# Embedding loaded and projected in the second quad, and half of a down unit loaded early in its place

## What was changed

- p and `w_ple_proj` are no longer loaded before and during attention, but by GpSimd's queue after the first quad's scatter, into `x_sb` and `pool_area`; transposes, products and copies out stand in the second quad, behind its up products and ahead of its down products, in two PSUM banks used in turn.
- The two result areas (`v_area`, first half of `hT`) take experts 0 and 1 of the first quad's last down unit (unit 11), loaded ahead of the routing's end; its ring slot then receives only the other two experts (1 MB).
- Pieces 0 and 1 of early unit 2 are issued after the last attention product, piece 3 by GpSimd; ScalarE's squares go to another dump area.
- In the routing waits TensorE runs fillers (128 x 128 products of the identity) instead of the embedding's products: 6, 5, 32 and 4.

```diff
+HALF_EARLY, HALF = 11, 2
...
+        half_early_place = [v_area[:, :], hT[:, 0:4, :].rearrange("p c t -> p (c t)")]
...
-        w_ple_sb = bias_area[:, :].rearrange("p (c n) -> p c n", c=2)
+        w_ple_sb = pool_area[:, 768:2816].rearrange("p (c n) -> p c n", c=2)
...
-        pT = attn_area[:, 1536:2048].rearrange("p (c t) -> p c t", c=2)
-        p_sb = h_sb[:, 0, 512:1024].rearrange("p (t n) -> p t n", t=TILES)
+        pT = x_sb[:, 0, 512:1024].rearrange("p (c t) -> p c t", c=2)
+        p_sb = x_sb[:, 0, 0:512].rearrange("p (t n) -> p t n", t=TILES)
+        square_dump = bias_area[:, 0:512]
...
+        def load_half_early(queue, e):
+
+            queue.dma_start(half_early_place[e], w_down[0, HALF_EARLY % 4][:, e, :]).then_inc(half_early_in, 16)
...
# SyncE, load_step
-                    if comes_by_part(stage, q, kind):
+                    if stage == "first" and u == HALF_EARLY:
+                        sp.dma_start(expert_unit(position % RING)[:, HALF:, :], w_down[quad0 + q, part][:, HALF:, :]
+                                     ).then_inc(arrived[position % RING], 16)
+                    elif comes_by_part(stage, q, kind):
...
# SyncE, main order
+            sp.wait_ge(attn_ps, HEADS // 2)
+            load_early(sp, 1, (0, 1), second_early_in)
+            load_half_early(sp, 0)
             for t in range(TILES):
                 sp.wait_ge(summed, 2 * t + 2)
                 load_early(sp, 2, (t,), third_early_in_sp)
-            sp.wait_ge(squared, squares(1, 1) + 2)
-            load_early(sp, 1, (0,), second_early_in)
             sp.wait_ge(logitsT_ps, 1)
             load_early(sp, 1, (2,), second_early_in)
-            sp.wait_ge(ple_ps, 2 * TILES)
-            load_early(sp, 1, (1, 3), second_early_in)
+            load_half_early(sp, 1)
             load_step(0, 0, slot_in, ring_free, 0, in_ring[RING:], "first")
...
# ScalarE: pT's copy and the four ple copies leave the routing stage
+            def embedded_out():
+
+                act.wait_ge(pT_ps, 1)
+                act.copy(pT, psum[:, 6, :].rearrange("p (c t) -> p c t", c=2)).then_inc(pT_sb, 1)
+                for t in range(TILES):
+                    for half in range(2):
+                        act.wait_ge(ple_ps, 2 * t + half + 1)
+                        act.copy(ple[t][:, 512 * half:512 * half + 512], psum[:, 6 + half, :]).then_inc(ple_sb, 1)
...
# GpSimd
-            pool.dma_start(p_sb, p_dram).then_inc(p_in, 16)
...
             load_early(pool, 0, (2, 3), first_early_in)
-            pool.dma_start(w_ple_sb, w_ple).then_inc(w_ple_in, 16)
+            load_early(pool, 1, (3,), second_early_in_pool)
             load_early(pool, 2, (2, 3), third_early_in)

             pool.wait_ge(main_s["scattered"], 2)
             pool.dma_start(g_final_row, a["g_final"].rearrange("(o n) -> o n", o=1)).then_inc(gain_row_in, 16)
+            pool.dma_start(p_sb, p_dram).then_inc(p_in, 16)
+            pool.dma_start(w_ple_sb, w_ple).then_inc(w_ple_in, 16)
...
# TensorE, routing: the transposes of p go, and
-            embed(0, 0, 0)
+            stay_warm(0, 6)
...
-            embed(0, 0, 1)
+            stay_warm(0, 5)
...
-            embed(0, 1, 0)
-            embed(0, 1, 1)
-            embed(1, 0, 0)
-            embed(1, 0, 1)
-            embed(1, 1, 0)
+            stay_warm(0, 32)
...
-            embed(1, 1, 1)
+            stay_warm(0, 4)
+
+            def embed():
+
+                pe.wait_ge(p_in, 16)
+                for c in range(2):
+                    for t in range(TILES):
+                        last = pe.transpose(psum[:, 6, SEQ * c + P * t:SEQ * c + P * t + P],
+                                            p_sb[:, t, c * P:(c + 1) * P], ident)
+                last.then_inc(pT_ps, 1)
+                pe.wait_ge(pT_sb, 1)
+                pe.wait_ge(w_ple_in, 16)
+                for t in range(TILES):
+                    for half in range(2):
+                        if t:
+                            pe.wait_ge(ple_sb, half + 1)
+                        for c in range(2):
+                            last = pe.matmul(psum[:, 6 + half, :], pT[:, c, t * P:(t + 1) * P],
+                                             w_ple_sb[:, c, 512 * half:512 * half + 512], start=(c == 0), stop=(c == 1))
+                        last.then_inc(ple_ps, 1)
+                pe.wait_ge(ple_sb, 2 * TILES)
...
# TensorE, unit_in
+                    if first_quad and u == HALF_EARLY:
+                        pe.wait_ge(half_early_in, 16 * HALF)
+                        return [[(half_early_place[e] if e < HALF else expert_unit(position % RING)[:, e, :]
+                                  )[:, lo:lo + 512] for lo in (0, 512)] for e in range(QUAD)]
...
# TensorE, second quad, behind the gain's broadcast
                         pe.wait_ge(gain_ready, 1)
+                        embed()
```

More of the change, by code:

```diff
@@ L233, in layer_kernel @@
                  "scattered")
-        first_early_in, second_early_in, third_early_in, third_early_in_sp = map(
-            sem, ("first_early_in", "second_early_in", "third_early_in", "third_early_in_sp"))
+        first_early_in, second_early_in, second_early_in_pool, third_early_in, third_early_in_sp, half_early_in = map(
+            sem, ("first_early_in", "second_early_in", "second_early_in_pool", "third_early_in", "third_early_in_sp",
+                  "half_early_in"))
         w_in_u, w_in_qk, w_in_v = map(sem, ("w_in_first_u", "w_in_first_qk", "w_in_first_v"))
@@ L432, in square @@
                 column = sum_column(which, t, part)
-                act.activation(scratch[:, 0:source.shape[1]], source, ACT.Square,
+                act.activation(square_dump if which == 1 else scratch[:, 0:source.shape[1]], source, ACT.Square,
                                accum_out=sum_sq[:, column:column + 1]).then_inc(squared, 1)
@@ L522, in _ @@
             load_table(ACT.Exp)
-            ple_out(0, 0)
-            ple_out(0, 1)
-            ple_out(1, 0)
             act.wait_ge(exp_in, 2)
@@ L531, in _ @@
             load_table(ACT.Silu)
-            ple_out(1, 1)
             def moe_step(step, s, first_quad=False, quads=QUADS_PER_STEP):
@@ L544, in moe_step @@
                                  ).then_inc(gain_ready, 1)
+                        embedded_out()
                     act.wait_ge(s["hidT_ps"], n + 1)
@@ L794, in _ @@
                 scaled(h + 1)
-            dve.wait_ge(pT_ps, 1)
             for t in range(TILES):
@@ L1046, in turn, with stay_warm @@
                         last.then_inc(turned_ps, 1)
-            def stay_warm(bank, n, what=filler):
+            def stay_warm(bank, n, what=ident):
                 for _ in range(n):
@@ L1054, in _ @@
             pe.wait_ge(filler_ready, 1)
-            stay_warm(7, 9)
+            stay_warm(7, 9, filler)
             pe.wait_ge(ident_in, 16)
@@ L1199, in _ @@
             mix(2, 0, False, False)
[L1201 to L1207, removed]
             pe.wait_ge(attnT_sb, 4)
@@ L1213, in _ @@
             for t in range(TILES):
-                if t:
-                    pe.wait_ge(pT_sb, 1)
-                    pe.wait_ge(attnT_sb, 4)
                 turn(1, t, h_sb)
[L1218 to L1225, removed]
-            embed(0, 0, 0)
+            stay_warm(0, 6)
             pe.wait_ge(router_ready, 5 + GROUPS)
@@ L1277, in unit_in @@
                         which = EARLY.index(u)
-                        for arrived_early, n_parts in (((first_early_in, 4),), ((second_early_in, 4),),
+                        for arrived_early, n_parts in (((first_early_in, 4),), ((second_early_in, 3), (second_early_in_pool, 1)),
                                                        ((third_early_in, 3), (third_early_in_sp, 2)))[which]:
@@ L1384, in moe_step @@
                     last.then_inc(s["down_ps"], 1)
-                    if first_quad and q == 0:
-                        pe.wait_ge(ple_sb, 2 * TILES)
                     pe.wait_ge(s["down_act"], n + 1)
```

## What the kernel has to compute

```python
h = rms_norm(x, g_mix);  z = h @ w_in                      # q, k, v, u
x = x + concat(attention(q, k, v), pool_mixer(u)) @ w_out
x = x + hier_moe(rms_norm(x, g_ffn))                       # 32 SwiGLU experts, two of them for each token
x = x + (p @ w_ple_proj) * sigmoid(rms_norm(x, g_ple) @ w_ple_gate)
out = rms_norm(x, g_final)
# SEQ 256, D_MODEL 1024, D_EXPERT 512; p is 256 x 256, w_ple_proj 256 x 1024; all float32
```

## Baseline

| | |
|---|---|
| median of 3 runs | 585.72 us (585.49 to 586.59) |
| profiled execution, its own time | 585.7 us |
| span of the profiled execution | 583.6 us |
| TensorE busy | 440.1 us (75%) |
| VectorE busy | 85.4 us (15%) |
| ScalarE busy | 74.4 us (13%) |
| GpSimd busy | 21.3 us (4%) |
| moved by DMA | 223.75 MB, mean 383 GB/s over the span |
| chain that ended last | DMA 48%, PE 45% |

### Profiler output for the unedited kernel

How to read it: one execution, slowest core, us unless ns; L and a number is a source line. 1 busy time by engine, 2 the same in 40 slices (tenths; PEclk the granted TensorE clock), 3 DMA queues, 4 the chain that set the end, 5 groups by cost and what they waited for, 6 DMA issues and landing times.

```text
span 583.6 us, 6436 instructions
## 1 busy us (share of the span) xinstructions
PE 440.1 (75%) x2711; PEld 217.7 (37%) x2711; DVE 85.4 (15%) x245; ACT 74.4 (13%) x197; POOL 21.3 (4%) x42
## 2 busy tenths in 40 slices
PE   9999999998946864487448754875475596778993
PEld 8886544542512331123112411231124141444551
DVE  2005341520100110011001000100013010011116
ACT  4001142620001000000000000000000000021116
POOL 0108001000000000000000000000000000000000
PEclk9999999999967886878787778777886887899998
DMA  8999959789999999999999999999999999999941
GB/s 318 407 311 354 414 218 357 286 298 411 431 424 428 428 428 429 427 427 426 431 427 429 427 428 428 430 430 428 427 427 427 426 428 428 376 360 361 361 163 72
DMA packets 43225, 223.75 MB, mean 383 GB/s; under 512 B 4432, under 2 KB 21504, under 8 KB 32576
## 3 DMA queue, kind: packets, MB, share of 16 engines
q1 hardware_dynamic: 41472, 217.80, 91.9%
q0 software_dynamic: 1568, 5.52, 2.6%
q10 hardware_dynamic: 160, 0.07, 0.0%
HBM read 222.32 MB, written 1.06 MB: 383 GB/s over the span
## 4 chain that ended last, share of the span: by engine, by line
DMA 48%; PE 45%; SPq 2%; issue 2%; DVE 1%; ACT 1%; DVEq 0%; ACTq 0%
DMA ring<-in_w_down 20%; DMA ring<-in_w_up 19%; PE psum L1312 11%; DMA ring<-in_w_gate 9%; PE psum L1072 7%; PE psum L1292 5%; PE psum L1127 5%; PE psum L1437 3%; PE psum L1076 2%; PE psum L1265 2%; PE psum L1051 1%; PE psum L1392 1%; SPq L369 1%; PE psum L1220 1%; PE psum L1489 1%
## 5 line engine op out<-in xcount | busy, mean ns | idle before, releaser
L1312 PE MATMUL psum<-ring,bias_area 128*32 128x512 f32 x896 | 127.9, 727 | 93.6 <-DMA ring<-in_w_down 41.3
L1312 PEld LDWEIGHTS psum<-ring,bias_area 128*32 128x32 f32 x896 | 33.3, 129 | 168.9 <-issue 168.0
L1072 PE MATMUL psum<-hT,ring 128*128 128x256 f32 x192 | 42.1, 380 | 0.0
L1265 PEld LDWEIGHTS psum<-pool_area,h_sb 128*128 128x128 f32 x256 | 34.8, 216 | 19.1 <-issue 17.7
L1265 PE MATMUL psum<-pool_area,h_sb 128*128 128x128 f32 x256 | 36.5, 303 | 6.8 <-issue 6.2
L1437 PE MATMUL psum<-ring,bias_area 128*32 128x512 f32 x256 | 33.0, 674 | 10.4 <-DMA ring<-in_w_up 6.3
L1072 PEld LDWEIGHTS psum<-hT,ring 128*128 128x128 f32 x192 | 36.3, 190 | 5.4 <-issue 0.4
L1489 PE MATMUL psum<-ring,bias_area 128*128 128x512 f32 (+1 forms) x80 | 30.6, 517 | 0.4 <-ACT bias_area L575 0.4
L1127 PE MATMUL psum<-ring,hT 128*128 128x512 f32 x64 | 29.5, 599 | 0.0
L1392 PE MATMUL psum<-qk_area,pool_area 128*128 128x512 f32 x48 | 22.0, 601 | 5.4 <-DVE qk_area L928 5.4
L1292 PE MATMUL psum<-ring,bias_area 128*32 128x512 f32 x208 | 24.1, 595 | 0.7 <-ACT bias_area L546 0.7
(11 more groups left out here) (199 smaller groups left out, 319.7 us busy)
## 6 DMA issues: line engine op xcount, KB each, us to landing
ring<-in_w_down SPq DMA_DIRECT2D x32, 2048.0 KB, 17.8
ring<-in_w_gate SPq DMA_DIRECT2D x31, 2048.0 KB, 18.9
ring<-in_w_up SPq DMA_DIRECT2D x30, 2048.0 KB, 19.4
ring<-in_w_in SPq DMA_DIRECT2D x3, 2048.0 KB, 18.2
ring<-in_w_out SPq DMA_DIRECT2D x2, 2048.0 KB, 10.0
ring<-in_w_ple_gate SPq DMA_DIRECT2D x4, 1024.0 KB, 14.4
x_sb<-in_x SPq DMA_DIRECT2D x2, 512.0 KB, 4.4
ring<-in_w_in SPq DMA_DIRECT2D x1, 1024.0 KB, 8.8
```

The source lines that it names most:

```text
L1072: return pe.matmul(psum[:, chunk_bank[m], half:half + SEQ], w[c // 2][:, c % 2, P * m:P * m + P], hT[:, c, :], start=(c == 0 and m % 2 == ...
L1265: last = pe.matmul(psum[:, bank, P * (c % 4):P * (c % 4) + P], eighths(h_sb, t, c), select[:, t, :, :], start=(t == 0), stop=(t == 1))
L1312: last = pe.matmul(psum[SLOTS * e:SLOTS * e + SLOTS, bank, :], lhsT[:, SLOTS * e:SLOTS * e + SLOTS], slots[e][:, lo:lo + 512], start=start ...
```

## Timing with the edit

The kernel now needs 1.1% more time.

The changed kernel took 592.09 us (median of 4, 591.74 to 592.32), the kernel before it 585.61 us beside it (585.35 to 586.59). The ratio is 1.0107, with a 95% interval of 1.009 to 1.0125: 6.5 us slower, where 2.0 us were forecast, and outside the range given.

A forecast was written before the change was run, and what follows sets the result against it. Behind the first quad the full DMA queue was taken to set the end, by its bytes and by when it fills. 3.1 us for bytes less 1.1 us for earlier slots gave 2.0 us slower, 587.7 us, range 586.0 to 589.0.

The forecast's parts named there:

- The bytes: Second quad, under the full DMA queue: 1.31 MB more (embedding's weights and p) at 428 GB/s, costing 3.1 us.
- The halved load: Down unit 11's ring load, before the queue fills: gains almost nothing by itself, the next load being issued only at 126.69 us.
- TensorE's chain: Up to the first quad's gate products: transposes (0.44 us) go, shorter fillers save about 0.6 us; slots free about 1.0 us earlier.
- the sum of 2.0 us: Whole kernel: 3.1 us for added bytes less 1.1 us gained by earlier slots, so 2.0 us slower.
- step from 1.0 us to a gain of 1.1 us: Load behind the half: slots about 1.0 us earlier let it flow from 127.3 instead of 128.4 us, gaining 1.1 us.
- The embedding's products in the second quad: TensorE in the second quad: the embedding's own products fall into a wait for weights and cost nothing.

## Review

### Why the prediction was wrong

**The main cause.** The change made the kernel 6.5 us slower (592.1 against 585.6 us), and two parts account for it: fillers on TensorE that ran past the wait for VectorE's choice of the experts, and 1.31 MB moved under a full DMA queue. Cutting the largest group of fillers in the router's wait from 32 to 16 took 2.9 us off the changed kernel (592.1 to 589.2 us). Leaving out the loads of p and `w_ple_proj` in the second quad took 3.6 us off (592.1 to 588.5 us). The two make 6.5 us together, though no run had both out at once. Both end in the same place: from about 125 us before and 132 us after the change, until about 475 us, the DMA queue is full, at 428 GB/s for most of it, and it ends later when it fills later or has more to carry.

**The bytes: right.** The prediction said that 1.31 MB of embedding more under a full queue would cost 3.1 us. The queue ran at 428 GB/s before and after, and without the two loads the span of the profiled execution shrank by 3.3 us, 0.2 us of it already there at the first returned slot, that is, when the first load behind the eight that fill the ring is issued (the medians: by 3.6 us).

**The halved load: right.** It was said to gain almost nothing, as the next load waits for a slot and not for the queue. With the unit loaded whole again the time was 592.07 against 592.09 us. The queue simply worked at 422 and 397 GB/s in the four us in which it otherwise showed 211 and 160. With short fillers the same step made 0.7 us (589.0 against 588.3 us, with ranges that overlap), where 1 MB under a full queue is 2.5 us.

**TensorE's chain: wrong, and this is the step that failed.** The prediction had the chain up to the first quad's gate products shorten by 1.0 us: 0.44 us for transposes that go, and about 0.6 us where two products of 1.06 and 0.94 us become shorter fillers. The 0.6 us were worked out from no row, and the largest group, 32 fillers in place of five products, stood in the sum at nothing. A filler took 0.226 us. None of the groups was shorter than what it replaced: 5 fillers took 1.31 us for the product's 1.06, 4 took 0.97 us for 0.94, and 32 took 7.22 us for 4.37. When the 32 began, the chain stood at 111.50 us against 111.45 us before, so nothing of the transposes' 0.44 us was left; the 32 added 2.85 us. VectorE was ready at about 115.4 us; the products that follow started at 118.55 us. All first-quad slots came back 2.9 us later instead of 1.0 us earlier, an error of 3.9 us. With it the sum of 2.0 us becomes 5.9, of the 6.5 measured. (The prediction's step from 1.0 us to a gain of 1.1 us is a slip of 0.1 us: 128.4 less 1.0 is 127.4 and not 127.3.)

The evidence was at hand before: the five products in this place, of 512 columns, took 4.37 us, 0.87 us each. A quarter of the columns makes an estimate of 0.22 us, and 32 of them 7 us against the 4 us in which VectorE worked. The transposes are a poor measure for it: one of 128 columns is one record of 0.11 us, where a plain float32 product is two.

The Trainium skill, "FP8 and Floating Point Precision", section "TensorE Precision Notes", says that true FP32 takes four passes through the array. The Trainium skill, "TensorE: Matmul & The Clock Gate", section "Wait — 56ns, not 53.3ns?", gives 55.6 ns from the start of one back-to-back product of 128 columns to the next at 2.4 GHz. An estimate from both is 4 x 55.6 = 222 ns for a filler. The trace agrees: 226 ns, at a granted clock of 1.00 in that stretch.

**With that term mended the sum nearly holds.** With the fillers cut to 3, 2, 16 and 2 the first slot came back 0.9 us earlier than in the kernel before, near the 1.0 us assumed, and the kernel took 588.3 us, a ratio of 1.0034 (1.0011 to 1.0057), where the prediction had said 587.7 for the change. So the change also loses without its long fillers: they are 2.9 (the group of 32 alone) to 3.8 us (all four groups) of the 6.5, and the rest, about 2.7 us, is in the design, which takes bytes out of a stretch that had room and puts others under the full queue.

**The embedding's products in the second quad: right with the long fillers, open with short ones.** They were to cost nothing. In the changed kernel without the two loads, all products in place, the time from the first returned slot to the end was 462.1 us, against 461.9 us before. With short fillers the products hold back four slots until 208.6 instead of 204.5 us, and the queue dips to 385 GB/s for 6 us, about 0.6 us in that trace. With the products left out as well, the time from the first slot to the end was 465.0 instead of 466.1 us, but the medians were 588.2 and 588.3 us. So a cost of up to 1 us is read from one trace of each and not confirmed by the times.

**The clock is no part of the delay.** It was granted in full (1.00) from 96 to 126 us in the kernel before, with products in the waits, in the changed kernel with 32 fillers, and with 16. The extra ones kept nothing warm that had not been warm. No run left the fillers out altogether, so whether any are needed stays open.

### What to carry to other kernels

Size a filler by the trace's time for one *call* of that very form (records per call times their mean), and end it ahead of the engine that it waits for: a filler that overruns its wait is an ordinary delay on the critical chain. Before moving bytes between stretches, ask of each stretch whether the queue is full there: taking 1 MB out of a load whose successor waits for a slot gained 0.0 us (with shorter fillers 0.7 us, within the spread), while putting 1.31 MB under a full queue cost its full 3.1 us. Here, what came early was worth something only if the moment at which the queue became full moved with it.

### What the runs showed of the hardware

- A float32 product of 128 columns took 226 ns as two records of 113 ns, a float32 transpose of the same shape 110 ns as one (four in 0.44 us).
- The DMA queue carried a late megabyte at no cost at all where it would else have run dry: 592.07 against 592.09 us.
- Two executions with the same instructions up to the second quad differed by 0.66 us within the first 8 us: in their chains the first projections started at 7.74 us in one and at 8.40 us in the other. Differences of the times below that need the position of a later event, such as the first returned slot, beside them.
